# Input projection as three products of split halves, with the weights in a two-slot ring and the input loaded twice

**Profile.** One profiled execution on the slowest core, in us unless ns is written; L12 is line 12 of the kernel. 1 busy time (PEld: TensorE's weight loads), 2 busy tenths in 40 slices (PEclk: granted clock), 3 DMA queues, 4 the chain that ended last, 5 costly groups with the idle time before them and its releaser, 6 DMA issues. The chain is left out here.

```text
span 1492.0 us, 20612 instructions
## 1 busy us (share of the span) xinstructions
PE 1419.7 (95%) x6599; PEld 1116.9 (75%) x6599; DVE 1218.3 (82%) x1012; ACT 980.1 (66%) x711; POOL 446.0 (30%) x310
## 2 busy tenths in 40 slices
PE   7999979998999999999999999999999999999990
PEld 3466548986888888888888888888888888888870
DVE  5533366477999999999999999999999999999984
ACT  2244660165777777777777777777777777777752
POOL 4200124152333333333333343333322333332001
PEclk9999999999999999999999999999999999999995
DMA  8221135469999999999999999999999999999904
GB/s 265 67 60 57 39 124 223 175 249 348 362 379 386 381 375 385 384 379 371 374 380 385 378 389 383 383 392 382 377 381 373 372 380 384 374 377 370 370 15 156
DMA packets 86455, 461.97 MB, mean 310 GB/s; under 512 B 11928, under 2 KB 26522, under 8 KB 37274
## 3 DMA queue, kind: packets, MB, share of 16 engines
q1 hardware_dynamic: 75190, 431.91, 73.7%
q0 software_dynamic: 9792, 27.01, 7.9%
q10 hardware_dynamic: 1444, 2.66, 0.6%
HBM read 443.92 MB, written 26.28 MB: 315 GB/s over the span
## 5 line engine op out<-in xcount | busy, mean ns | idle before, releaser
L1445 DVE TENSOR_TENSOR lo<-raw,hi 128x2048 fp32r<-128x2048 f32 x384 | 866.3, 2289 | 74.5 <-ACT hi L1276 73.7
L1276 ACT ACTIVATE hi<-raw 128x2048 fp32r<-128x2048 f32 x384 | 736.9, 1928 | 247.5 <-PE banks L1628 247.3
L1628 PE MATMUL banks<-hi,x_hi 128*128 128x512 f32 x1024 | 281.4, 397 | 7.7 <-DVE x_lo L1469 6.6
L1628 PE MATMUL banks<-lo,x_hi 128*128 128x512 f32 x1024 | 274.6, 390 | 0.0
L1628 PE MATMUL banks<-hi,x_lo 128*128 128x512 f32 x1024 | 273.9, 389 | 0.0
L1372 POOL TENSOR_SCALAR sel<-cst,rank_e 128x128 bf16<-128x128 f32 x120 | 214.7, 1800 | 132.5 <-issue 132.5
L1628 PEld LDWEIGHTS banks<-lo,x_hi 128*128 128x128 f32 x1024 | 192.8, 188 | 40.9
L1628 PEld LDWEIGHTS banks<-hi,x_lo 128*128 128x128 f32 x1024 | 192.2, 188 | 40.5
L1628 PEld LDWEIGHTS banks<-hi,x_hi 128*128 128x128 f32 x1024 | 187.8, 188 | 45.2 <-issue 9.6
L1395 POOL DMA_INDIRECT acc_dram<-ye,dst_row x32 | 52.0, 1625 | 377.4 <-ACT ye L1301 377.4
L1628 PE MATMUL banks<-hi,a_hi 128*128 128x512 f32 x512 | 161.3, 396 | 2.7 <-DVE a_lo L1474 2.7
(11 more groups left out here) (281 smaller groups left out, 1173.9 us busy)
## 6 DMA issues: line engine op xcount, KB each, us to landing
raw<-in_w_exp_in SPq DMA_DIRECT2D x256, 1024.0 KB, 7.7
raw<-in_w_exp_out SPq DMA_DIRECT2D x128, 1024.0 KB, 6.8
raw<-in_w_in SPq DMA_DIRECT2D x9, 1024.0 KB, 8.1
raw<-in_w_out SPq DMA_DIRECT2D x4, 1024.0 KB, 5.0
x<-in_x SPq DMA_DIRECT2D x4, 512.0 KB, 5.9
h_dram<-x SPq DMA_DIRECT2D x4, 512.0 KB, 2.6
bias_in<-bias_dram SPq DMA_DIRECT2D x128, 3.0 KB
s<-acc_dram SPq DMA_DIRECT2D x4, 512.0 KB, 5.4
```

The lines of the kernel that those rows point to most:

```text
L1276: act.activation(hi[:, c0 % PARTS, :], raw[:, c0 % RAW, :], ACT.Copy).then_inc(hi_done, 1)
L1445: dve.tensor_tensor(lo[:, c0 % PARTS, :], raw[:, c0 % RAW, :], hi[:, c0 % PARTS, :].bitcast(F32), ALU.subtract).then_inc(lo_done, 1)
L1628: last = pe.matmul(psum[:, bank + n, :], s[:, k, :], w[:, at:at + 512], start=(first and m == 0 and new), stop=(closes and m == steps - 1 ...
```

**Old kernel.**

| what | value |
|---|---|
| median time, three runs | 1495.2 us |
| profiled execution: its time, its span | 1493.68 us, 1492.0 us |
| busy: PE, DVE, ACT, POOL | 95%, 82%, 66%, 30% |
| granted TensorE clock, mean | 0.982 of full speed |
| PE busy in 60 to 80 us, in 200 to 220 us | 20.00 us, 14.91 us |
| SyncE waits for projection jobs to free the ring (L399) | 125.2 us in 7 waits, the longest 26.6 us |
| load of one w_in chunk, issue to landing | 8.1 us median |

**Reference program.**

```python
def reference(x, ...):                       # x: 512 tokens x 1024, float32
    h = layer_norm(x, ln_in_g, ln_in_b)
    mixed = hybrid_mixer(h, w_in, b_in, ...)
    h = layer_norm(DN_ALPHA * h + mixed, ln1_g, ln1_b)
    ff = moe_ffn(h, ...)                     # top 4 of 32 experts, each 1024 -> 2048 -> 1024
    return layer_norm(DN_ALPHA * h + ff, ln2_g, ln2_b)

def hybrid_mixer(h, ...):
    proj = h @ w_in + b_in                   # 1024 x 2304: the input projection
    lru_x, lru_gate, sq, sk, sv, bq, bk, bv = split(proj)
    y_lru = rg_lru(lru_x, lru_gate, ...)             # convolution, gates, recurrence
    y_swa = sliding_window_gqa(sq, sk, sv, ...)
    y_sb = stick_breaking(bq, bk, bv)                # 4 heads
    y = concatenate([group_rms(y_lru), group_rms(y_swa), group_rms(y_sb)])
    return y @ w_out + b_out                 # the output projection
```

**Modification.** Each half chunk of w_in (128 columns) is copied by ScalarE to a float32r half w_hi, and VectorE writes w_lo = w - w_hi; both have two slots, as has the ring of raw chunks for chunks 0 to 10 (chunks 11 and 12 have two slots of their own). hT_hi is made by ScalarE from PSUM, GpSimd subtracts the shift from it, and VectorE makes hT_lo. Every job of the projection is three products: hi*hi, lo*hi, hi*lo. The sv job is made like the others and then turned by a new job u0. The SBUF of x holds GpSimd's differences meanwhile, so x is loaded again behind the last chunk; ScalarE normalises it after job q0, and GpSimd makes the residual from it, ahead of its second split_biases.

```diff
-MIX_RAW = 4
+MIX_SLOTS = 4
+MIX_RAW = 2
+def mixer_slot(g):
+    return g % MIX_RAW if g < 11 else MIX_RAW + g % MIX_RAW
...
 # STEPS
-... + jobs("sv") + [("a", 1)]
+... + jobs("sv") + [("a", 1)] + jobs("u0")
-         + jobs("q0", "v0", "v1", "v2", "v3") + [("norm", 0), ("squares", 1)] + ...
+         + jobs("q0") + [("res", 0)] + jobs("v0", "v1", "v2", "v3") + [("norm", 0), ("squares", 1)] + ...
...
 # SyncE
                     if g >= MIX_RAW:
-                        sp.wait_ge(job_ready, DONE_WITH[g - MIX_RAW])
-                    sp.dma_start(mixer_raw(g), mixer_chunk(g)).then_inc(mix_in[g % MIX_RAW], 16)
+                        sp.wait_ge(job_ready, DONE_WITH[(g if g < 11 else g - 2) - MIX_RAW])
+                    sp.dma_start(mixer_raw(g), mixer_chunk(g)).then_inc(mix_in[mixer_slot(g)], 16)
+                sp.dma_start(gain_in, wide(t["ln_in_g"])).then_inc(wide_in, 16)
+                for i in range(NT):
+                    sp.dma_start(x[:, i, :], t["x"][P * i:P * i + P, :]).then_inc(x_back[i], 16)
+                sp.dma_start(shift_in, wide(t["ln_in_b"])).then_inc(wide_in, 16)
...
 # ScalarE
+                def w_part(u):
+                    g = u // 2
+                    act.wait_ge(mix_in[mixer_slot(g)], mixer_full(g))
+                    if g >= MIX_RAW:
+                        act.wait_ge(job_ready, DONE_WITH[g - MIX_RAW])
+                    act.activation(mixer_hi(g)[:, :, half_of(u)], mixer_raw(g)[:, :, half_of(u)],
+                                   ACT.Copy).then_inc(w_hi_done, 1)
+                w_part(0)
                 for k in range(KD):
                     act.wait_ge(hT_ready, k + 1)
-                    act.activation(hT[:, k, :], psum[:, k, :], ACT.Identity, scale=..., bias=...)
+                    act.activation(hT_hi[:, k, :], psum[:, k, :], ACT.Identity, scale=..., bias=...)
+                w_part(1)
...
                         job(n)
+                        if n in IN_ORDER and IN_ORDER.index(n) + 2 < len(IN_ORDER):
+                            w_part(IN_ORDER.index(n) + 2)
+                    elif what == "res":
+                        act.wait_ge(off0_ready, 1)
+                        for i in range(NT):
+                            act.wait_ge(x_back[i], 16)
+                            act.activation(x[:, i, :], x[:, i, :], ACT.Identity, scale=rstd0[:, i:i + 1],
+                                           bias=shift0[:, i:i + 1]).then_inc(x_again, 1)
...
 # GpSimd
-                pool.wait_ge(wide_in, 16 * 3)
-                for i in range(NT):
-                    pool.tensor_tensor(x[:, i, :], x[:, i, :], gain_b, ALU.mult)
-                pool.drain()
-                for i in range(NT):
-                    last = pool.tensor_tensor(x[:, i, :], x[:, i, :], shift_b, ALU.add)
-                last.then_inc(res_ready, 1)
+                for k in range(KD):
+                    pool.wait_ge(hT_copied, k + 1)
+                    pool.wait_ge(hT_ready, KD if k >= KD - 2 else k + 1)
+                    pool.tensor_scalar(h_raw[:, k, :], hT_hi[:, k, :].bitcast(F32), vec[:, V_LNB + k:V_LNB + k + 1], None,
+                                       ALU.subtract).then_inc(h_off, 1)
...
-                    if h >= 2:
-                        split_biases(h - 2)
+                    if h == 2:
+                        split_biases(0)
+                pool.wait_ge(wide_in, 16 * 3)
+                pool.tensor_scalar(gain_in, gain_in, ALPHA_DN, None, ALU.mult)
+                pool.tensor_scalar(shift_in, shift_in, ALPHA_DN, None, ALU.mult)
+                pool.drain()
+                pool.tensor_tensor(shift_in, shift_in, bout_b[:, :], ALU.add)
+                for i in range(NT):
+                    pool.wait_ge(x_again, i + 1)
+                    pool.tensor_tensor(x[:, i, :], x[:, i, :], gain_in, ALU.mult)
+                    pool.drain()
+                    pool.tensor_tensor(x[:, i, :], x[:, i, :], shift_in, ALU.add).then_inc(res_ready, 1)
+                split_biases(1)
...
 # VectorE
+                def w_part(u):
+                    dve.wait_ge(w_hi_done, u + 1)
+                    dve.tensor_tensor(mixer_lo(u // 2)[:, :, half_of(u)], mixer_raw(u // 2)[:, :, half_of(u)],
+                                      mixer_hi(u // 2)[:, :, half_of(u)].bitcast(F32), ALU.subtract).then_inc(w_lo_done, 1)
+                def h_part(k):
+                    dve.wait_ge(h_off, k + 1)
+                    dve.scalar_tensor_tensor(hT_lo[:, k, :], psum[:, k, :], vec[:, V_LNG + k:V_LNG + k + 1], h_raw[:, k, :],
+                                             ALU.mult, ALU.subtract).then_inc(hT_lo_ready, 1)
...
+                w_part(0)
+                for k in range(KD):
+                    h_part(k)
+                w_part(1)
...
                 for what, n in STEPS:
+                    if what == "job" and n in IN_ORDER and IN_ORDER.index(n) + 2 < len(IN_ORDER):
+                        w_part(IN_ORDER.index(n) + 2)
...
-                dve.wait_ge(res_ready, 1)
-                for i in range(NT):
-                    dve.scalar_tensor_tensor(x[:, i, :], x[:, i, :], ALPHA_DN, bout_b[:, :], ALU.mult, ALU.add)
...
                 for i in range(NT):
+                    dve.wait_ge(res_ready, i + 1)
...
 # TensorE
-                        for k in range(KD):
-                            last = pe.matmul(bank, w[:, k, P * half:P * half + P], hT[:, k, :], start=(k == 0),
-                                             stop=(k == KD - 1))
+                        for w, h, signal, done in ((high, hT_hi, hT_copied, w_hi_done), (low, hT_hi, None, w_lo_done),
+                                                   (high, hT_lo, hT_lo_ready, w_lo_done)):
+                            pe.wait_ge(done, u + 1)
+                            if u == 0 and w is high and h is hT_hi:
+                                pe.wait_ge(hT_lo_ready, 1)
                             for k in range(KD):
+                                if u == 0 and signal is not None:
+                                    pe.wait_ge(signal, k + 1)
+                                last = pe.matmul(bank, w[:, k, own], h[:, k, :], ...)
+                    if name == "u0":
+                        pe.wait_ge(job_copied, JOB["sv"] + 1)
+                        for i in range(NT):
+                            last = pe.transpose(bank[:, P * i:P * i + P], tmp[:, P * i:P * i + P], ident)
```

More of the change, by code:

```diff
@@ L76, with mixer_full @@
            ("sk", "sv"), ("g0", "g1"), ("g2", "g3")]
-MIX_RAW = 4
+MIX_SLOTS = 4
+MIX_RAW = 2
+def mixer_slot(g):
+    return g % MIX_RAW if g < 11 else MIX_RAW + g % MIX_RAW
+def mixer_full(g):
+    return 16 * (g // MIX_RAW + 1) if g < 11 else 16
 C_ID = 0
@@ L166 @@
          + [("z", 0)] + jobs("bv0") + [("lru", 0)] + jobs("bv1") + [("s", 0)] + jobs("sq0") + [("a", 0)]
-         + [("z", 1)] + jobs("sq1", "sk") + [("lru", 1), ("s", 1)] + jobs("sv") + [("a", 1)]
+         + [("z", 1)] + jobs("sq1", "sk") + [("lru", 1), ("s", 1)] + jobs("sv") + [("a", 1)] + jobs("u0")
          + [("z", 2)] + jobs("g0", "w0", "w1", "w2", "w3") + [("window", 0), ("s", 2)] + jobs("g1", "g2") + [("a", 2)]
          + [("z", 3)] + jobs("g3", "t0", "t1", "t2", "t3") + [("lru", 2), ("squares", 0), ("s", 3)]
-         + jobs("q0", "v0", "v1", "v2", "v3") + [("norm", 0), ("squares", 1)] + jobs("q1") + [("a", 3), ("norm", 1)]
+         + jobs("q0") + [("res", 0)] + jobs("v0", "v1", "v2", "v3") + [("norm", 0), ("squares", 1)] + jobs("q1") + [("a", 3), ("norm", 1)]
          + [("squares", 2)] + jobs("q2") + [("norm", 2)])
@@ L175 @@
 DONE_WITH = [max(JOB[name] for name in names) + 1 for names in IN_JOBS]
+IN_ORDER = [name for names in IN_JOBS for name in names]
 def hybrid_layer(nc, t, out):
@@ L202, in hybrid_layer @@
         vec = sb("vec", [P, NVEC])
+        with ExitStack() as other:
+            w_lo = sb("w_lo", [P, MIX_RAW, CW], F32R, other)
+            w_hi = sb("w_hi", [P, MIX_RAW, CW], F32R, other)
         raw = sb("raw", [P, RAW, CW])
@@ L224, in hybrid_layer @@
         gain_b, shift_b = affine[:, 0, :], affine[:, 1, :]
+        with ExitStack() as other:
+            hT_lo = sb("hT_lo", [P, KD, SEQ], F32R, other)
+            hT_hi = sb("hT_hi", [P, KD, SEQ], F32R, other)
         x = mb("x", [P, NT, D])
-        hT = mb("hT", [P, KD, SEQ])
+        h1T = mb("h1T", [P, KD, SEQ])
+        h_raw = x[:, :, :].rearrange("p i (a s) -> p (i a) s", a=2)
+        gain_in, shift_in = (h1T[:, 2 * a:2 * a + 2, :].rearrange("p a s -> p (a s)") for a in range(2))
+        rstd0 = mb("rstd0", [P, NT])
+        shift0 = mb("shift0", [P, NT])
         y = mb("y", [P, KD, SEQ])
@@ L231, in hybrid_layer @@
         bout_b = mb("bout_b", [P, D])
-        vrow = mb("vrow", [1, 384])
+        vrow = mb("vrow", [1, 256])
         relb = mb("relb", [BKT, 4])
@@ L272, in hybrid_layer @@
         prob = affine[:, :, :].rearrange("p a (b c) -> p (a b) c", c=P)
-        spare = raw[:, MIX_RAW + 2:RAW, :].rearrange("p s n -> p (s n)")
```

(118 more changed lines are left out.)

**After the run.** Run time went up by 0.78%.

The changed kernel takes 1507.68 us (median of four runs, 1505.47 to 1509.15) against 1495.85 us for the kernel before on the same chip: a ratio of 1.0078, with a 95% interval of 1.0066 to 1.0091. It is 11.8 us slower.

What follows compares the result with a forecast made beforehand. TensorE was taken to bound the projection until about 145 us, ScalarE and VectorE the part from about 160 us. Savings of 29 us less 24 us given back made -5 to -6 us: 1489 us, range 1480 to 1500 us.

Steps and rivals of the forecast that it cites:

- a split job takes 5.5 us instead of 7.0 us: Projection on TensorE: 24 split products of 0.23 us replace a 7.0 us float32 job; 15 jobs save about 22 us.
- The two bv jobs: Projection on TensorE: these two jobs were to save some 4 us, beside the 15 jobs' 22 us.
- TensorE, busy without a gap until about 145 us, sets the pace there: Projection until about 145 us: TensorE is the limit, so its shorter work gains together about 29 us.
- the last three gate jobs: Projection jobs lying where TensorE is not the limit: 4 to 5 us of the gain given back.
- the four normalisations cost 4 us: ScalarE, between q0 and the v jobs, on the chain at the end: 4 us, by half of 1928 ns each.
- the first job ends 5 us later through GpSimd's differences: Projection's start: waiting for eight differences of 1.4 us; ends some 5 us later instead of 1.5 us earlier, costing 7 us.
- splits and GpSimd's slowing of VectorE cost 5 us: Half-chunk splits delay copies and steps where ScalarE and VectorE lead, and GpSimd's longer work slows VectorE's norms: 5 us.
- waits for the two-slot ring cost 3 us: Weight chunks of the projection: waiting for a free slot in the ring costs 3 us.
- the way to 1503 us through late chunks: Chunk load and splits 10.2 us against TensorE's 11 us; 2 us late on seven chunks returns 14 us, about 1503 us.
- the slow side: Whole kernel: slower than before, given a chance of 0.21, against 0.62 for faster by over 0.2%.

**Why the prediction was wrong.**

Forecast were 1489 us, 6 to 7 us faster, with a range of 1480 to 1500 us; measured were 1507.68 us, 11.8 us slower. The main cause is that much of the saved matmul time turned into waits behind ScalarE, VectorE and GpSimd, behind which TensorE's clock was at half, while new work was put into just that chain. Three measurements show it. Leaving 5.5 us more of matmuls out of three jobs left the ratio where it was (1.0080 against 1.0078), and the waits grew by 5.5 us. Moving the four new normalisations of x out of the chain brought the kernel to 1500.1 us. Filling TensorE's waits with dummy matmuls as well brought it to 1490.8 us, which is 0.2% under the kernel before.

- That a split job takes 5.5 us instead of 7.0 us: right. Two jobs start 5.50 us apart at full clock. The two bv jobs together save 2.6 us (17.0 to 14.4 us, with what lies between them) where 4 us were forecast.
- That TensorE, busy without a gap until about 145 us, sets the pace there, so that its saved time is saved: the step that failed. It read a busy TensorE as the limit. Among the stick-breaking heads this holds only from a head's logits (step z) to its suffix sums (step s), where 6.1 us were saved over three heads. From there to the value products, TensorE had just enough jobs to fill the time that ScalarE, VectorE and GpSimd need for the masked weights: its waits for them rose from 2.1 to 13.8 us, and this part grew by 3.9 us, 2.7 us of which went when the new splits of the later weights were cut to an eighth. The value products behind the waits, with what follows them up to the next head, took 6.7 us more, and the stretch as a whole grew from 100.0 to 104.5 us. By the forecast's own terms it should have shrunk by some 12 us, before what splits cost there; only 4 to 5 us had been struck off, for the last three gate jobs.
- No term for the clock: missing. In the changed kernel, behind waits of 2.7 to 6 us, value products that take 2.3 to 2.4 us took 4.1 to 4.6 us. With the normalisations late, holding the clock was worth 8.7 us (ratios of 1.0038 and 0.998), more than any single cost in the forecast, of which the largest was 7 us.
- That the four normalisations cost 4 us: the mechanism was right, the size was not. They took 1.24 us each instead of 0.96 us, waited 0.8 us for the reloaded x, and q1 behind them ran at the low clock (3.75 instead of 1.95 us). Moving them gave 6 us (ratios of 1.0078 and 1.0038).
- That the first job ends 5 us later through GpSimd's differences: right, a little more. The second job starts 6.2 us later, and GpSimd took 1.56 us for each difference. With 1.5 us saved in each of the eight jobs ahead of the first z step, the forecast's terms put that step 5 us ahead; it was 3.1 us ahead, and 0.1 to 1.7 us in six other kernels with the same code there.
- That splits and GpSimd's slowing of VectorE cost 5 us: seen in the timelines, not settled in the times. Leaving the residual work out altogether was no faster (1500.5 us) than moving only the normalisations. Shortening the late splits to an eighth took 5.3 us out of the stretch among the heads in one timeline and moved the median by less than its spread.
- That waits for the two-slot ring cost 3 us, and the way to 1503 us through late chunks: not there. No wait of TensorE in the projection ended on a chunk of weights, and ScalarE waited 3.1 us in all for them. The kernel ended on the slow side, but by another way.

**What to carry to other kernels.**

A busy engine is the limit only where its neighbours wait for it. Before shortening its work, follow each chain that runs beside it (here scan, subtraction, exponential, mask) and ask how long it takes alone; where it takes nearly as long, the saving ends as a wait. Ask it job by job: work shortened ahead of the step that starts the chain was saved here, work shortened behind it was not. Price then what a wait does to TensorE's clock: in this kernel a few us of idle time made the next matmuls take up to twice as long, and cheap dummy matmuls in the wait gave that back. New elementwise work goes where its result is needed last; the same four instructions cost 6 us ahead of the window attention's value jobs and nothing that could be measured behind q2, the sum for the last norm.

**What the runs showed of the hardware.**

The granted clock around the value products of head 1 in the changed kernel, in stretches of 5 us (TensorE busy first, the clock behind POOL's entry, then DMA share and GB/s):

```profile
130.00:135.00 5.00, 5.00 (x24) 4.10 (x22) 4.89 (x7) 2.85 (x5) 0.00 (x0) 1.00 0.00 0
135.00:140.00 5.00, 0.40 (x2) 0.00 (x0) 3.90 (x5) 1.07 (x1) 0.00 (x0) 0.92 0.65 206
140.00:145.00 5.00, 3.65 (x6) 1.90 (x7) 1.23 (x1) 1.83 (x3) 1.03 (x4) 0.50 0.01 4
145.00:150.00 5.00, 5.00 (x23) 3.85 (x22) 1.24 (x2) 2.90 (x6) 0.00 (x0) 0.90 0.00 0
```

The clock is full while TensorE works, falls during the wait and is 0.50 (1.2 of 2.4 GHz) while the products run that everything behind them waits for. The Trainium skill, "TensorE: Matmul & The Clock Gate", Part 1, says that an idle TensorE is gated to 1.2 GHz and a busy one gets 2.4 GHz; this trace agrees. The same part puts the cost of warming up at under 1% of a typical kernel's span and advises against fitting a model to a particular count of slow matmuls. The 8.7 us that dummy matmuls in the waits gave back are 0.6% of the kernel, so the bound holds, and yet they decide the sign of this change.

I had not expected how short the waits are that a half clock followed, nor that its effect varies. Behind waits of 1.35 and 1.74 us the value products of head 0 took 2.42 us; behind waits of 2.66 to 2.68 us they took 3.63, 4.04, 4.11 and 4.12 us in four kernels with the same code there. Nor does the length of the last wait decide it alone: behind a wait of 2.01 us the four matmuls of q2, the last norm's sum, took 1.95 us in the changed kernel and 3.63 us in the one whose normalisations stand behind q2. The same code at the start shows it as well: the first product of the second job, eight matmuls at 32 us, took 2.12 us in the profiled execution of the changed kernel and 3.4 to 3.8 us in the six others.
